# RMSNorm's reciprocal root on GpSimd by a power, and a third phase reordered one tile further ahead

## The chip, the cores and the metric

The kernel runs on the 8 cores of one Trainium2 chip (trn2). Every core runs the same program on its own share of the tokens, and no data passes between cores. The metric is device time in microseconds of the slowest core.

## The reference

One layer of an encoder trunk, with model width 1024 (D), on 16384 prompt tokens and 8 short sequences of 32 tokens:

```python
def _rms(x, g):
    y = x32 * lax.rsqrt(jnp.mean(x32 * x32, axis=-1, keepdims=True) + EPS) * g
...
    h = _rms(x, g_mix)
    z = h @ w_in
...
    x = x + jnp.concatenate([a, b], axis=-1) @ w_out
    f = jax.nn.relu(_rms(x, g_mlp) @ w_up)
    x = x + (f * f) @ w_down
    x = x + (p @ w_ple) * jax.nn.sigmoid(_rms(x, g_ple) @ w_ple_gate)
...
    y_prompt = _rms(xp, g_final)
```

The four uses of `_rms` are what the change is about: before the mixer, before the MLP, before the gate, and at the end. `a` and `b` are a gated convolution and a trailing mean with a small linear map.

## The kernel before

**Tiles.** A core holds 2048 prompt tokens and one sample sequence of 32 tokens in SBUF for the whole run (`xr`). `MAIN` lists five tiles: p0 to p3 with 512 tokens each, as 4 sub-tiles of 128 rows, and `smp` with 32 rows. A halo tile of 16 rows runs ahead of them in phase 1 only.

**Phases.** Phase 1 (to about 315 us) is the mixer. Phase 2 (to about 837 us) is the MLP in 8 blocks of 512 hidden columns; each block runs over the five tiles. Phase 3 (from 837 us) is the gated residual from `p` and the final norm with the store of the result. A barrier stands between phases.

**How the order is set.** `Prog` is a small scheduler written by hand. `pg.op` appends an operation to its engine's list and works out from the slots it reads and writes which semaphores it must wait for. Each engine then runs its own list strictly in that order, so the order of the Python calls sets the order in every queue. Transfers are put on SP's queue or on POOL's.

**The norm.** `nstage_a` (L237) is the row-wise half. ACT makes one `Square` with a row sum for each sub-tile (L243). Then ACT makes `Sqrt` of the mean plus eps for all sub-tiles at once (L246), a 128x4 operation. DVE makes the reciprocal (L249), and DVE then scales the rows, one instruction for each sub-tile (L251). `nstage_b` (L256) turns the result round: PE transposes 8 blocks into one of two PSUM banks (L264), and ACT copies each bank to SBUF (L272), four times for a tile.

**Phase 3.** `load_p` issues a tile's `p` on POOL's queue. `nst3_a` and `nst3_b` are the two halves of the norm. `ple_stage` transposes `p` on PE (L650), copies it on ACT into the single buffer `pT` (L654), and then runs eight groups for a tile (two for `smp`). A group is 2 matmuls of `p` (L660) into bank 2 or 3, 8 gate matmuls (L664) into bank 4 or 5, the sigmoid on ACT (L668), the product on DVE (L670), which frees the bank of L660, and the addition to `xr` on POOL (L673). There are two banks of each kind, so group 2 of a tile can't start on PE before the product of group 0 has been read. `final_stage` makes the squares on ACT (L683), `Sqrt` on ACT (L686), the reciprocal on DVE (L688), and for each sub-tile a scaling on DVE into one of two `ytile` buffers (L691) and a store on SP's queue (L700). The third scaling of a tile waits for the first store.

The buffers `hb3` (scaled rows) and `pT` are single; `hT3` (turned rows) and `pb` (`p`) are double. The loop at the end of phase 3 is:

```python
        load_p(0, MAIN[0])
        nst3_a(0, MAIN[0]); nst3_b(0, MAIN[0])
        for i, tile in enumerate(MAIN):
            if i + 1 < len(MAIN):
                load_p(i + 1, MAIN[i + 1])
                nst3_a(i + 1, MAIN[i + 1])
            ple_stage(i, tile)
            if i + 1 < len(MAIN):
                nst3_b(i + 1, MAIN[i + 1])
            if i >= 1:
                final_stage(i - 1, MAIN[i - 1])
        final_stage(len(MAIN) - 1, MAIN[-1])
```

In phase 2, `n2a` is the row-wise half and is called in block 0 only. `load_w2` issues a block's weights on POOL's queue.

Of the kernel before, what the change touches and what calls it, by code (L numbers as in the profile page):

```python
# [7 lines left out]
AF = mybir.ActivationFunctionType  # L8
ALU = mybir.AluOpType

NCORES = 8
D = 1024
# [7 lines left out]
EPS = 1e-6  # L20
# [159 lines left out]
def build_program():  # L180
# [24 lines left out]
    pg = Prog(nc)  # L205

    def vf32(off, n):
        return arena[:, off // 4: off // 4 + n]
# [7 lines left out]
    pers = Bump(0, ARENA_BYTES)  # L216
    o = pers.take(17 * 4096); xr = vf32(o, 17 * 1024).rearrange("p (s d) -> p s d", s=17)
    o = pers.take(256); identb = vbf(o, 128)
    o = pers.take(512); identf = vf32(o, 128)
    o = pers.take(64); ccol = vf32(o, 16)  # L220
    o = pers.take(64); epsc = vf32(o, 1)
    o = pers.take(256); invc = vf32(o, 64).rearrange("p (g n) -> p g n", g=4)
    o = pers.take(3 * 2 * 32); stat = vf32(o, 48)
    o = pers.take(4096); gbc_a = vf32(o, 1024)
    o = pers.take(8192); up_b0 = vbf(o, 4096).rearrange("p (k n) -> p k n", k=8)
# [4 lines left out]
    MAIN = TILES[1:]  # L230
# [6 lines left out]
    def nstage_a(tile, gbc, gkey, junk, hb, hbk="hb"):  # L237
        name, ntok, nsub, rows, xs0 = tile
        k = statflip[0]; statflip[0] ^= 1
        ssq = stat[:, k * 24: k * 24 + 8]; std = stat[:, k * 24 + 8: k * 24 + 16]; rstd = stat[:, k * 24 + 16: k * 24 + 24]  # L240
        skey = ("stat", k)
        for s in range(nsub):
            pg.op("act", lambda e, s=s: e.activation(out=junk[:rows, :], in_=xr[:rows, xs0 + s, :], func=AF.Square,  # L243
                                                     accum_out=ssq[:rows, s:s + 1]),
                  reads=[xkey(xs0 + s)], writes=[("junk",), skey])
        pg.op("act", lambda e: e.activation(out=std[:rows, 0:nsub], in_=ssq[:rows, 0:nsub], func=AF.Sqrt,  # L246
                                            bias=epsc[:rows, :], scale=1.0 / D),
              reads=[skey, ("const",)], writes=[skey])
        pg.op("dve", lambda e: e.reciprocal(out=rstd[:rows, 0:nsub], in_=std[:rows, 0:nsub]), reads=[skey], writes=[skey])  # L249
        for s in range(nsub):  # L250
            pg.op("dve", lambda e, s=s: e.scalar_tensor_tensor(out=hb[:rows, s, :], in0=xr[:rows, xs0 + s, :],  # L251
                                                               scalar=rstd[:rows, s:s + 1], in1=gbc[:rows, :],
                                                               op0=ALU.mult, op1=ALU.mult),
                  reads=[xkey(xs0 + s), skey, gkey], writes=[(hbk, s)])
# [20 lines left out]

    def setup_consts(crow):
        pg.op("pool", lambda e: e.memset(epsc, EPS), writes=[("const",)])
        pg.op("pool", lambda e: e.iota(identf, pattern=[[1, 128]], base=0, channel_multiplier=-1,
                                       allow_small_or_imprecise_dtypes=True), writes=[("identf",)])
        pg.op("dve", lambda e: e.tensor_scalar(out=identf, in0=identf, scalar1=0.0, scalar2=None, op0=ALU.is_equal),  # L280
              reads=[("identf",)], writes=[("identf",)])
        pg.op("dve", lambda e: e.tensor_copy(out=identb, in_=identf), reads=[("identf",)], writes=[("const",)])
        pg.dma("sp", lambda e: e.dma_start(out=invc, in_=invcnt.rearrange("p (g n) -> p g n", g=4)), writes=[("invc",)])
        pg.dma("sp", lambda e: e.dma_start(out=crow[0:12, :], in_=w_conv.rearrange("k (c p) -> (k c) p", p=128)),
               writes=[("crow",)])
        pg.dma("sp", lambda e: e.dma_start(out=crow[12:16, :], in_=pool_scale.rearrange("(c p) -> c p", p=128)),
               writes=[("crow",)])
        pg.op("pe", lambda e: e.transpose(out=PS[7][:, 0:16], in_=crow[0:16, :], identity=identf[0:16, 0:16]),
              reads=[("crow",), ("identf",)], writes=[("ps", 7)])
        pg.op("dve", lambda e: e.tensor_copy(out=ccol, in_=PS[7][:, 0:16]), reads=[("ps", 7)], writes=[("ccol",)])  # L290
# [5 lines left out]
    o = r1.take(2048); junk1 = vbf(o, 1024)  # L296
# [314 lines left out]
    if STOP_AFTER_PHASE >= 3:  # L611
# [14 lines left out]
        def load_p(i, tile):  # L626
            name, ntok, nsub, rows, xs0 = tile
            if name == "smp":
                pg.dma("pool", lambda e: e.dma_start(out=pb[0:NSAMP, i % 2, 0, :], in_=psm[:, :]), writes=[("pb", i % 2)])
            else:  # L630
                t = int(name[1:])
                pg.dma("pool", lambda e, t=t: e.dma_start(out=pb[:, i % 2, :, :],
                                                          in_=pp[TS * t:TS * (t + 1), :].rearrange("(s p) n -> p s n", p=128)),
                       writes=[("pb", i % 2)])

        def nst3_a(i, tile):
            nstage_a(tile, gbc_a, ("gbc_a",), junk3, hb3)

        def nst3_b(i, tile):
            nstage_b(tile, hb3, hT3[:, i % 2, :, :], ("hT3", i % 2), (0, 1), split_evac=False)  # L640

        yrot = [0]; srot = [0]

        def ple_stage(i, tile):
            name, ntok, nsub, rows, xs0 = tile
            tv = ps_bf(6)
            fns = []
            for s in range(nsub):
                for k in range(2):
# [3 lines left out]
            pg.op("pe", fns, reads=[("pb", i % 2), ("const",)], writes=[("ps", 6)])  # L653
            pg.op("act", lambda e: e.activation(out=pT[:, :, 0:ntok], in_=tv[:, :, 0:ntok], func=AF.Copy),  # L654
                  reads=[("ps", 6)], writes=[("pT",)])
            for s in range(nsub):
                for hf in range(2):
                    q = srot[0] % 2; srot[0] += 1
# [18 lines left out]
        def final_stage(i, tile):  # L677
# [4 lines left out]
            for s in range(nsub):  # L682
                pg.op("act", lambda e, s=s: e.activation(out=junk3[:rows, :], in_=xr[:rows, xs0 + s, :], func=AF.Square,  # L683
                                                         accum_out=ssq[:rows, s:s + 1]),
                      reads=[xkey(xs0 + s)], writes=[("junk",), skey])
            pg.op("act", lambda e: e.activation(out=std[:rows, 0:nsub], in_=ssq[:rows, 0:nsub], func=AF.Sqrt,  # L686
                                                bias=epsc[:rows, :], scale=1.0 / D), reads=[skey, ("const",)], writes=[skey])
            pg.op("dve", lambda e: e.reciprocal(out=rstd[:rows, 0:nsub], in_=std[:rows, 0:nsub]), reads=[skey], writes=[skey])  # L688
            for s in range(nsub):
                ys = yrot[0] % 2; yrot[0] += 1  # L690
                pg.op("dve", lambda e, s=s, ys=ys: e.scalar_tensor_tensor(out=ytile[:rows, ys, :], in0=xr[:rows, xs0 + s, :],  # L691
# [6 lines left out]
                else:  # L698
                    r0 = (xs0 + s) * 128
                    pg.dma("sp", lambda e, ys=ys, r0=r0: e.dma_start(out=y_p[r0:r0 + 128, :], in_=ytile[:, ys, :]),  # L700
                           reads=[("ytile", ys)], store=True)

        load_p(0, MAIN[0])
        nst3_a(0, MAIN[0]); nst3_b(0, MAIN[0])
        for i, tile in enumerate(MAIN):
            if i + 1 < len(MAIN):
                load_p(i + 1, MAIN[i + 1])
                nst3_a(i + 1, MAIN[i + 1])
            ple_stage(i, tile)
            if i + 1 < len(MAIN):  # L710
                nst3_b(i + 1, MAIN[i + 1])
            if i >= 1:
                final_stage(i - 1, MAIN[i - 1])
        final_stage(len(MAIN) - 1, MAIN[-1])

    if STOP_AFTER_PHASE < 3:
        for t in range(4):
# [60 lines left out]
```

How the kernel before makes its waits and increments, by code:

```python
            def body(e):  # L149
                for waits, fns, inc in self.ops[engname]:
                    for sid, val in waits:
                        e.wait_ge(so[sid], val)
                    last = None
                    for f in fns:
                        last = f(e)
                    if inc is not None and last is not None:
                        last.then_inc(so[inc[0]], inc[1])
```

## Time and profile before

| | |
|---|---|
| median of 2 runs | 1023.43 us (1023.24 to 1023.63) |
| the profiled execution | 1024.56 us |
| its span on the slowest core (core 6), first to last instruction | 1023.0 us |
| spans of the eight cores | 1015.5 to 1023.0 us |
| mean granted TensorE clock of the cores | 0.917 to 0.922 of full speed |
| busy: PE, DVE, ACT, POOL | 77%, 48%, 28%, 16% of the span |
| phase 3 | 837 us to 1023 us |

The profiled execution takes 1.56 us more than its span, and 1.13 us more than the median of the runs. Times in the trace are counted from the span's start. A row of the timeline gives start, length, engine, line, operation, and in square brackets how long the engine had sat idle before it and what released it. Granted clock 1.00 is 2.4 GHz and 0.50 is 1.2 GHz.

### The profile page before, as it was taken

How to read it: one execution, taken by the hardware profiler on the slowest of the kernel's cores; microseconds unless marked ns; L12 is line 12 of the kernel's file. 1: busy time of each engine (PE TensorE's matmuls, PEld its weight loads, DVE VectorE, ACT ScalarE, POOL GpSimd, SP SyncE). 2: the span in 40 equal slices, each digit the busy share in tenths (PEclk: the TensorE clock that was granted, in tenths of full speed). 3: DMA queues.
4: the chain of work that ended last, by engine and by line, in shares of the span. 5: the costliest groups of instructions: out<-in, count | busy, mean ns of one | idle time of the engine just before them, and what ended most of it. 6: DMA issues, size and time to landing. Idle time of an engine off the chain costs nothing.

```text
span 1023.0 us, 12663 instructions; the slowest of 8 cores (1015.5 to 1023.0 us)
## 1 busy us (share of the span) xinstructions
PE 792.5 (77%) x4127; PEld 369.4 (36%) x4199; DVE 494.4 (48%) x708; ACT 289.7 (28%) x503; POOL 163.9 (16%) x171
## 2 busy tenths in 40 slices
PE   0039798888873758999999999999999965585562
PEld 0024343434341324444444444444444432332220
DVE  0028374552632454656565566656555654225334
ACT  1052231413113633111211111121112124545543
POOL 2008172543310000000000000000000000341230
PEclk9999998999876879999999999999999995896786
DMA  8994000000006100272205032220400021002104
GB/s 198 246 187 64 1 1 1 0 1 1 1 3 106 20 1 0 43 123 39 46 1 83 1 46 38 43 42 11 72 1 1 1 49 15 11 11 83 58 25 169
DMA packets 27237, 47.04 MB, mean 46 GB/s; under 512 B 1651, under 2 KB 16035, under 8 KB 27174
## 3 DMA queue, kind: packets, MB, share of 16 engines
q0 software_dynamic: 21776, 26.89, 17.2%
q1 hardware_dynamic: 5398, 19.35, 5.7%
q8 instruction: 35, 0.57, 0.2%
q14 instruction: 28, 0.23, 0.1%
HBM read 64.53 MB, written 8.59 MB: 71 GB/s over the span
## 4 chain that ended last, share of the span: by engine, by line
PE 68%; ACT 10%; DVE 9%; DMA 7%; issue 5%; POOL 0%; DVEq 0%; ACTq 0%; SPq 0%; POOLq 0%
PE ps L566 23%; PE ps L550 21%; PE ps L347 8%; PE ps L447 7%; PE ps L664 6%; DMA arena<-w_in 5%; ACT arena L272 4%; ACT arena L243 3%; DVE arena L410 3%; DVE arena L251 3%; PE ps L660 2%; PE ps L264 1%; ACT arena L683 1%; DVE arena L406 1%; DVE arena L401 1%
## 5 line engine op out<-in xcount | busy, mean ns | idle before, releaser
L566 PE MATMUL ps<-arena 128*128 128x512 bf16 (+1 forms) x1066 | 242.6, 383 | 12.6 <-DVE arena L571 11.2
L550 PE MATMUL ps<-arena 128*128 128x512 bf16 (+1 forms) x1254 | 236.5, 341 | 5.9 <-ACT arena L272 3.4
L571 DVE TENSOR_TENSOR arena<-arena,ps 128x512 f32<-128x512 f32 (+1 forms) x272 | 184.4, 686 | 37.9 <-PE ps L566 25.8
L555 ACT ACTIVATE arena<-ps 128x512 f32<-128x512 f32 (+1 forms) x160 | 82.7, 517 | 382.7 <-PE ps L550 368.6
L557 DVE TENSOR_TENSOR arena<-arena 128x512 bf16<-128x512 f32 (+1 forms) x160 | 93.8, 591 | 147.6 <-ACT arena L555 147.3
L347 PE MATMUL ps<-arena 128*128 128x512 bf16 (+2 forms) x724 | 125.2, 328 | 51.4 <-DMA arena<-w_in 37.6
L566 PEld LDWEIGHTS ps<-arena 128*128 128x128 bf16 (+1 forms) x1088 | 105.4, 98 | 141.6 <-issue 24.4
L550 PEld LDWEIGHTS ps<-arena 128*128 128x128 bf16 x1280 | 108.5, 98 | 131.4 <-issue 13.0
L347 PEld LDWEIGHTS ps<-arena 128*128 128x128 bf16 x736 | 57.7, 102 | 117.5 <-issue 63.9
L264 PE MATMUL ps<-arena 128*128 128x128 bf16 (+2 forms) x416 | 35.5, 240 | 66.3 <-DVE arena L251 47.3
L272 ACT ACTIVATE arena<-ps 128x1024 bf16<-128x1024 bf16 (+2 forms) x64 | 52.5, 821 | 94.9 <-PE ps L264 91.3
L363 POOL TENSOR_TENSOR arena<-arena 128x512 f32<-128x512 f32 (+7 forms) x50 | 53.8, 1075 | 142.9 <-ACT arena L375 137.9
L447 PE MATMUL ps<-arena 128*128 128x512 bf16 (+1 forms) x268 | 69.3, 424 | 6.2 <-ACT arena L425 6.0
L664 PE MATMUL ps<-arena 128*128 128x512 bf16 (+1 forms) x272 | 73.3, 418 | 0.0
L251 DVE SCALAR_TENSOR_TENSOR arena<-arena 128x1024 bf16<-128x1024 f32 (+2 forms) x52 | 69.0, 1383 | 3.4 <-DVE arena L249 1.2
L673 POOL TENSOR_TENSOR arena<-arena 128x512 f32<-128x512 f32 (+1 forms) x34 | 43.1, 1268 | 121.8 <-DVE arena L670 103.5
L660 PE MATMUL ps<-arena 128*128 128x512 bf16 (+1 forms) x60 | 21.4, 431 | 50.6 <-ACT arena L654 30.4
L243 ACT ACTIVATE arena<-arena 128x1024 bf16<-128x1024 f32 (+2 forms) x52 | 54.8, 1054 | 14.6 <-DVE arena L571 9.3
L249 DVE RECIPROCAL arena<-arena 128x4 f32<-128x4 f32 (+2 forms) x16 | 2.7, 170 | 114.2 <-ACT arena L246 114.2
L264 PEld LDWEIGHTS ps<-arena 128*128 128x128 bf16 (+2 forms) x416 | 28.8, 109 | 75.6 <-issue 73.9
L537 POOL DMA_DIRECT2D arena<-w_up x7 | 6.2, 890 | 310.0 <-PE ps L550 310.0
L451 DVE TENSOR_TENSOR arena<-arena,ps 128x512 f32<-128x512 f32 (+1 forms) x34 | 23.3, 687 | 60.2 <-PE ps L447 59.1
(64 smaller groups left out, 378.0 us busy)
## 6 DMA issues: line engine op xcount, KB each, us to landing
arena<-xp SPq DMA_DIRECT2D x4, 2048.0 KB, 23.1
arena<-w_up POOLq DMA_DIRECT2D x8, 1024.0 KB, 9.4
arena<-w_down POOLq DMA_DIRECT2D x8, 1024.0 KB, 9.4
y_p<-arena SPq DMA_DIRECT2D x16, 512.0 KB, 2.7
arena<-w_in POOLq DMA_DIRECT2D x4, 1024.0 KB, 44.7
arena<-w_out POOLq DMA_DIRECT2D x2, 1024.0 KB, 66.5
arena<-w_gate POOLq DMA_DIRECT2D x2, 1024.0 KB, 18.8
arena<-pp POOLq DMA_DIRECT2D x4, 256.0 KB, 5.9
```

What stands on the lines that cost most here:

```text
L243: pg.op("act", lambda e, s=s: e.activation(out=junk[:rows, :], in_=xr[:rows, xs0 + s, :], func=AF.Square, accum_out=ssq[:rows, s:s + 1]), ...
L251: pg.op("dve", lambda e, s=s: e.scalar_tensor_tensor(out=hb[:rows, s, :], in0=xr[:rows, xs0 + s, :], scalar=rstd[:rows, s:s + 1], in1=gbc[ ...
L264: fns.append(lambda e, s=s, c=c, tv=tv: e.transpose(out=tv[:, c % 2, s * 128: s * 128 + rows], in_=hb[:rows, s, c * 128:(c + 1) * 128], id ...
L272: pg.op("act", lambda e, cg=cg, tv=tv: e.activation(out=hT[:, 2 * cg:2 * cg + 2, 0:ntok], in_=tv[:, :, 0:ntok], func=AF.Copy), reads=[("ps ...
L347: fns.append(lambda e, k=k: e.matmul(PS[bank][:, 0:ntok], lhsT=win[:, k, col0:col0 + 128], rhs=hT1[:, k, 0:ntok], start=(k == 0), stop=(k ...
L447: fns.append(lambda e, k=k, ki=ki, s=s, hf=hf, b=b: e.matmul(PS[b][0:rows, :], lhsT=mix[:, k, s * 128:s * 128 + rows], rhs=wout[:, k, hf * ...
L550: fns = [lambda e, k=k, c=c, b=b: e.matmul(PS[b][:, 0:ntok], lhsT=UPB[j % 2][:, k, c * 128:(c + 1) * 128], rhs=h2T[:, k, t0:t0 + ntok], st ...
L555: pg.op("act", lambda e, b=b, rs=rs: e.activation(out=rtmp[:, rs, 0:ntok], in_=PS[b][:, 0:ntok], func=AF.Relu), reads=[("ps", b)], writes= ...
L557: pg.op("dve", lambda e, c=c, rs=rs: e.tensor_tensor(out=fT[:, w % 2, c, 0:ntok], in0=rtmp[:, rs, 0:ntok], in1=rtmp[:, rs, 0:ntok], op=ALU ...
L566: fns = [lambda e, k=k, s=s, hf=hf, b=b: e.matmul(PS[b][0:rows, :], lhsT=fT[:, w % 2, k, s * 128:s * 128 + rows], rhs=DNB[j % 2][:, k, hf ...
L571: pg.op("dve", lambda e, s=s, hf=hf, b=b: e.tensor_tensor(out=xr[:rows, xs0 + s, hf * 512:(hf + 1) * 512], in0=xr[:rows, xs0 + s, hf * 512 ...
L664: fns = [lambda e, k=k, s=s, hf=hf, bg=bg: e.matmul(PS[bg][0:rows, :], lhsT=hT3[:, i % 2, k, s * 128:s * 128 + rows], rhs=wgate[:, k, hf * ...
```

## The change

Two things are done. First, in `nstage_a` and `final_stage` the `Sqrt` on ACT and the reciprocal on DVE are replaced by two small operations on POOL: mean plus eps by a tensor_scalar, and then the power -0.5 by a tensor_tensor against a constant tile `mhalf` filled once with -0.5. This holds for all three phases and the halo. Second, the body of `ple_stage` is cut in two, `ple_pre` (transposing and copying `p`) and `ple_main` (the groups), and the loop of phase 3 is reordered.

```diff
+    o = pers.take(64); mhalf = vf32(o, 8)
...
-        pg.op("act", lambda e: e.activation(out=std[:rows, 0:nsub], in_=ssq[:rows, 0:nsub], func=AF.Sqrt,
-                                            bias=epsc[:rows, :], scale=1.0 / D),
-              reads=[skey, ("const",)], writes=[skey])
-        pg.op("dve", lambda e: e.reciprocal(out=rstd[:rows, 0:nsub], in_=std[:rows, 0:nsub]), reads=[skey], writes=[skey])
+        pg.op("pool", lambda e: e.tensor_scalar(out=std[:rows, 0:nsub], in0=ssq[:rows, 0:nsub], scalar1=1.0 / D, scalar2=EPS,
+                                                op0=ALU.mult, op1=ALU.add), reads=[skey], writes=[skey])
+        pg.op("pool", lambda e: e.tensor_tensor(out=rstd[:rows, 0:nsub], in0=std[:rows, 0:nsub], in1=mhalf[:rows, 0:nsub],
+                                                op=ALU.pow), reads=[skey, ("const",)], writes=[skey])
...
+        pg.op("pool", lambda e: e.memset(mhalf, -0.5), writes=[("const",)])
...
-        def ple_stage(i, tile):
+        def ple_pre(i, tile):
...
+        def ple_main(i, tile):
...
+        nT = len(MAIN)
         load_p(0, MAIN[0])
-        nst3_a(0, MAIN[0]); nst3_b(0, MAIN[0])
+        nst3_a(0, MAIN[0]); nst3_b(0, MAIN[0]); ple_pre(0, MAIN[0])
+        nst3_a(1, MAIN[1])
         for i, tile in enumerate(MAIN):
-            if i + 1 < len(MAIN):
+            if i + 1 < nT:
                 load_p(i + 1, MAIN[i + 1])
-                nst3_a(i + 1, MAIN[i + 1])
-            ple_stage(i, tile)
-            if i + 1 < len(MAIN):
+            ple_main(i, tile)
+            if i + 1 < nT:
                 nst3_b(i + 1, MAIN[i + 1])
+                ple_pre(i + 1, MAIN[i + 1])
             if i >= 1:
                 final_stage(i - 1, MAIN[i - 1])
-        final_stage(len(MAIN) - 1, MAIN[-1])
+            if i + 2 < nT:
+                nst3_a(i + 2, MAIN[i + 2])
+        final_stage(nT - 1, MAIN[-1])
```

`final_stage` has the same replacement of its two lines as `nstage_a`.

## Rows read from the trace of the kernel before

**Rows 1.** Busy time of core 6 in phases 2 and 3.

```profile
core 6: us, PE busy (x) PEld busy (x) DVE busy (x) ACT busy (x) POOL busy (x), PEclk, DMA share, GB/s
318.00:837.00 519.00, 481.15 (x2456) 223.18 (x2504) 296.27 (x454) 117.13 (x215) 11.32 (x14) 0.97 0.22 35
837.00:1023.00 186.00, 98.50 (x502) 46.94 (x510) 67.10 (x79) 94.69 (x147) 46.51 (x39) 0.77 0.19 58
```

**Rows 2.** PE's timeline in phase 3: transposes of tiles 1 to 4, third groups.

```profile
867.32 0.59 PE L660 MATMUL ps<-arena 128*128 128x512 bf16 x2 [0.50 <-DVE arena L670]
...
880.26 1.06 PE L264 MATMUL ps<-arena 128*128 128x128 bf16 x16
...
900.53 0.59 PE L660 MATMUL ps<-arena 128*128 128x512 bf16 x2
...
913.48 1.06 PE L264 MATMUL ps<-arena 128*128 128x128 bf16 x16
...
939.19 0.59 PE L660 MATMUL ps<-arena 128*128 128x512 bf16 x2 [0.65 <-DVE arena L670]
...
952.39 1.06 PE L264 MATMUL ps<-arena 128*128 128x128 bf16 x16
...
973.93 0.59 PE L660 MATMUL ps<-arena 128*128 128x512 bf16 x2 [0.88 <-DVE arena L670]
...
986.98 0.26 PE L264 MATMUL ps<-arena 32*128 32x32 bf16 x4
```

**Rows 3.** ACT's timeline in phase 3.

```profile
842.05 0.19 ACT L243 ACTIVATION_READ_ACCUMULATOR arena<-arena 128x1 f32 x1
...
853.57 1.05 ACT L243 ACTIVATE arena<-arena 128x1024 bf16<-128x1024 f32 x1
...
885.39 1.05 ACT L243 ACTIVATE arena<-arena 128x1024 bf16<-128x1024 f32 x1
...
890.06 0.19 ACT L243 ACTIVATION_READ_ACCUMULATOR arena<-arena 128x1 f32 x1
890.32 1.28 ACT L246 ACT_TABLE_LOAD   x1
...
891.82 1.00 ACT L654 ACTIVATE arena<-ps 128x1024 bf16<-128x1024 bf16 x1
...
989.17 1.05 ACT L683 ACTIVATE arena<-arena 128x1024 bf16<-128x1024 f32 x1
```

**Rows 4.** DVE's timeline, one row of phase 2 and five of phase 3.

```profile
321.30 4.87 DVE L251 SCALAR_TENSOR_TENSOR arena<-arena 128x1024 bf16<-128x1024 f32 x4 [0.70 <-DMA arena<-g_mlp]
...
843.08 4.87 DVE L251 SCALAR_TENSOR_TENSOR arena<-arena 128x1024 bf16<-128x1024 f32 x4 [0.17 <-DMA arena<-g_ple]
...
925.86 2.48 DVE L691 SCALAR_TENSOR_TENSOR arena<-arena 128x1024 f32<-128x1024 f32 x2 [0.17 <-DVE arena L688]
...
932.83 4.87 DVE L251 SCALAR_TENSOR_TENSOR arena<-arena 128x1024 bf16<-128x1024 f32 x4 [0.17 <-PE ps L660]
...
938.35 0.69 DVE L670 TENSOR_TENSOR arena<-ps,arena 128x512 f32<-128x512 f32 x1 [0.65 <-ACT arena L668]
...
1010.74 2.48 DVE L691 SCALAR_TENSOR_TENSOR arena<-arena 128x1024 f32<-128x1024 f32 x2 [0.17 <-DVE arena L688]
```

**Rows 5.** Two stretches of phase 3: PE idle, and after it (columns as Rows 1).

```profile
917.70:932.10 14.40, 0.00 (x0) 0.13 (x2) 4.72 (x5) 12.76 (x21) 0.00 (x0) 0.56 0.34 92
932.10:936.50 4.40, 4.39 (x11) 1.59 (x11) 4.23 (x6) 0.21 (x1) 0.00 (x0) 0.50 0.59 238
```

**Rows 6.** POOL's instructions by line and shape: busy us, mean ns, idle before.

```profile
L673 POOL TENSOR_TENSOR arena<-arena 128x512 f32<-128x512 f32 x32 | 40.6, 1268 | 108.3 <-DVE arena L670 90.1 <-ACT arena L668 17.7
...
L363 POOL TENSOR_TENSOR arena<-arena 128x32 f32<-128x32 f32 x4 | 1.0, 244 | 3.1 <-ACT arena L375 2.7
...
L383 POOL TENSOR_SCALAR arena<-arena 128x32 f32<-128x32 f32 x4 | 0.9, 217 | 0.6 <-POOL arena L363 0.6
```

**Rows 7.** Two transfers on POOL's queue: count, KB each, median us to landing.

```profile
arena<-w_up POOLq DMA_DIRECT2D x8, 1024.0 KB, 9.4
...
arena<-pp POOLq DMA_DIRECT2D x4, 256.0 KB, 5.9
```

More of the change, by code:

```diff
@@ L655, in ple_stage @@
                   reads=[("ps", 6)], writes=[("pT",)])
+        def ple_main(i, tile):
+            name, ntok, nsub, rows, xs0 = tile
             for s in range(nsub):
@@ L685, in final_stage @@
                       reads=[xkey(xs0 + s)], writes=[("junk",), skey])
-            pg.op("act", lambda e: e.activation(out=std[:rows, 0:nsub], in_=ssq[:rows, 0:nsub], func=AF.Sqrt,
-                                                bias=epsc[:rows, :], scale=1.0 / D), reads=[skey, ("const",)], writes=[skey])
-            pg.op("dve", lambda e: e.reciprocal(out=rstd[:rows, 0:nsub], in_=std[:rows, 0:nsub]), reads=[skey], writes=[skey])
+            pg.op("pool", lambda e: e.tensor_scalar(out=std[:rows, 0:nsub], in0=ssq[:rows, 0:nsub], scalar1=1.0 / D, scalar2=EPS,
+                                                    op0=ALU.mult, op1=ALU.add), reads=[skey], writes=[skey])
+            pg.op("pool", lambda e: e.tensor_tensor(out=rstd[:rows, 0:nsub], in0=std[:rows, 0:nsub], in1=mhalf[:rows, 0:nsub],
+                                                    op=ALU.pow), reads=[skey, ("const",)], writes=[skey])
             for s in range(nsub):
```

## The prediction

> **What bounds the kernel now.** I read the busy shares first, then the stretches by phase, then the engines' timelines of phase 3. In phase 2 PE is busy for 481 of 519 us at a granted clock of 0.97: PE is the bound there. In phase 3 it is busy for 98.5 of 186 us at 0.77, and no engine is near full: this phase is a chain handed between engines [rows 1]. The chain shows where a tile begins. PE turns a tile round (at 880.26, 913.48, 952.39, 986.98), and the next third group of matmuls starts at 900.53, 939.19 and 973.93: 20.3, 25.7 and 21.5 us later, though only two groups lie between [rows 2]. In between ACT makes the squares (885.39 to 890.25 for one tile), a table load of 1.28 us and then the copy of `p` (891.82), for which PE waits [rows 3]. DVE scales the final rows (from 925.86), then the next tile's rows (932.83), and only then makes the product that frees a PSUM bank (938.35); the third group follows it [rows 2, 4]. PE idles so long there that its clock falls: 0.56 over the idle 14.4 us, 0.50 over the next 4.4 us, in which 2.2 us worth of work is lost [rows 5].
>
> So the reader should watch one interval: from PE's turning of tile i to the third group of tile i. The six groups behind it run at a steady pace, 12.9 to 13.2 us up to the next turning [rows 2].
>
> **The change part by part.** *The root on POOL.* Before, from the end of the squares (842.24) to the first scaling (843.08) are 0.84 us, holding Sqrt and reciprocal [rows 3, 4]. After, there are three handoffs and two POOL operations. POOL's small tensor_scalar takes 0.22 us, and 0.15 us pass between two of its operations (0.6 us of idle time over 4) [rows 6]; with 0.2 us from ACT to POOL and from POOL to DVE (an estimate near that gap) this is 0.77 us plus the power. No row shows a power on POOL. Below it can't be: an addition of that instruction's kind takes 0.24 us on 32 columns, and this one has 4. Above I take the addition on 512 columns, 1.27 us [rows 6]. I choose 0.5 us, twice the small addition, which it is nearest to in size. Then the path is 1.27 us, 0.43 us longer than before, and each microsecond of power costs one wherever this is on the path.
>
> The Trainium skill (GPSIMD Engine Reference, section on instruction dispatch) says that the first call of freshly loaded code pays about 6 us that no instruction shows. No row here shows it; paid once on the path it would make 6 us more, and paid each time it is a rival below.
>
> *Table loads.* Square and Copy run after a sigmoid without a load, and only the Sqrt at 890.32 asks for one [rows 3]. So of ten loads in phase 3 (five for sigmoid, four for the final Sqrt, this one) one stays, and ACT loses nine of 1.28 us. The Trainium skill (ScalarE: Activation LUTs, section "What ACT_TABLE_LOAD costs") adds a drain of 1.38 us to each load, 2.66 us in all. The trace doesn't: the load ends at 891.60, and after the tiny Sqrt the copy starts at 891.82 [rows 3].
>
> *The new order, tile by tile.* The copy of `p` now stands right behind the copies of the turned tile, so PE may start two groups early. But their products stand on DVE behind the scalings, and these behind the squares, which now come after the copy. The third group waits as before. Call the interval from the end of the `p` copy to the third group the gate. With one norm ahead it is squares 4.86 (885.39 to 890.25) + 1.27 + scaling 4.87 + product 0.69 + 0.25 for two handoffs (an estimate) = 11.94 us [rows 3, 4]. With a final norm ahead, its scalings with their store wait add 6.97 us (925.86 to 932.83) [rows 4].
>
> - Tile 0: scalings end at 842.24 + 1.27 + 4.87 = 848.38, 0.43 later than before. To the squares of tile 1 there were 853.57 - 847.95 = 5.62 us; the `p` copy (1.00) comes in, so the gate opens at 855.0 and the third group starts at 866.9, 0.4 before the old 867.32 [rows 2 to 4].
> - PE had done both early groups by then and stood idle for several us; I let its clock fall at each gate, as in [rows 5], which costs 2.2 us in the six groups that now start slow (before, the slow stretch lay in the first two). Tile 1 is turned 1.8 us late.
> - Tile 1: 5.13 (880.26 to 885.39) + 1.00 + 11.94 = 18.1 against 20.3; with 2.2 for the clock the turning of tile 2 is again 1.8 us late [rows 2, 3].
> - Tile 2, with final norm 0 ahead: 6.13 + 4.86 + 1.27 + 6.97 + 4.87 + 0.94 = 25.0 against 25.7, + 2.2: 3.3 us late [rows 2 to 4].
> - Tile 3, with final norm 1 and the one-row-block norm of `smp` (1.27, an estimate at a quarter of 4.87): 21.4 against 21.5, + 2.2: tile 4 is turned 5.4 us late, at 992.4 [rows 2 to 4].
> - Tail: to the squares 2.19 us (986.98 to 989.17) and 0.2 for a small `p` copy; then 4.86 + 1.27 + 6.97, two products of 0.69, and on POOL two additions of 1.27 behind the first product, then root and power of final norm 3. Its scaling starts at 1012.4 against 1010.74 [rows 2 to 4, 6]. The table loads that stood here before are what wins back part of the 5.4.
>
> Phase 3 comes out 1.7 us longer, and 8.8 us of that sum are the clock.
>
> *Phases 1 and 2.* Same root, no new order. In phase 2 the first root is hidden: scaling waits 0.70 us more for a transfer (321.30) [rows 4]; four of five count. In phase 1 I count the first tile and half of four others, since DVE there also waits for PE. That makes 7 times 0.43 = 3.0 us.
>
> *POOL's queue.* The two operations stand behind ACT's squares, and POOL waits there in order. In phase 3 the additions behind them need the later products anyway. `load_p` of the next tile moves behind the root, but is needed only after a whole main stage; it lands 5.9 us after issue. In phase 2 the second block's weights move behind the third root, which falls in the first half of a block of 65 us (519 us over 8); they land in 9.4 us [rows 1, 7]. Both cost nothing; if cover failed, they would cost their landing once. SP's stores keep their places; the memset is one small instruction at the start.
>
> Sum: 1024.56 + 1.7 + 3.0 = 1029.3 for the profiled execution; the median lay 1.13 below it, so 1028. A power at 0.24 us takes off 0.26 x 14 = 3.6 us (7 roots on the path in phase 3, 7 outside); at 1.27 it adds 10.8.
>
> **The rivals.** *The clock holds.* PE now works in two bursts a tile, and the gate's idle time may be too short or too late for the clock to fall. Then four times 2.2 us go: 1019. For: in the idle stretch the clock was still up for part of the time (a mean of 0.56 is above 0.50). Against: the gate leaves PE 5 to 14 us idle [rows 5].
>
> *The power is slow.* This ends on the other side. On POOL a power may be a routine per element rather than one instruction. At 2.5 us the 14 places cost 28 us: 1056. It decides from 1.6 us on, where the sum passes 1044. For: nothing in the trace shows a power cheap. Against: four elements a row, and other small operations cost 0.2 us [rows 6]. In its worst form each power fetches code anew: by the skill's 6 us, an estimate of 84 us more.
>
> *The removed loads pay in full.* If ACT and not DVE sets the gate, nine loads of 1.28 us go: 1012 [rows 3]. By the skill's 2.66 us it would be 999. Against: the product waits behind DVE's scalings [rows 4].
>
> **How the numbers follow.** Forecast (power up to 1.6 us, clock falls): 0.60, 1028. Clock holds: 0.22, 1019. Slow power: 0.15. Loads in full: 0.03. The range goes from 1016 (clock holds, power at 0.24) to 1043, just short of where the slow power begins. Two per cent, about what a measurement of this kernel can tell, is 20 us. Slower by that is the slow power, 0.15; faster only the last rival at its better price, 0.02; the rest is 0.83.
>
> **What would show it.** One table load in phase 3; POOL's power under 1 us; the first two groups of a tile done, then PE idle until the product of the first; a clock of 0.50 behind that idle time; tile 4 turned near 992. I am wrong if the third group follows the sigmoid with DVE free, if POOL's power takes over 1.6 us, or if the clock stays at 1.00 through the gate.

## The result, and the profile after

The changed kernel takes 1038.3 us in the median of 11 runs (1036.0 to 1046.2); the kernel before, run beside it on the same chip, takes 1031.6 in the median of 10. Executions in which one die was disturbed are left out of the ratio, so it is not the quotient of these two medians (1.0065): it is 1.0107, with an interval of 1.0063 to 1.0152. That is 11 us of 1023.4. The forecast was 4.7 us slower in a range that reached to 1043: the sign and the range were right, and the forecast size was less than half of what came.

This table is used all the way down. The bounds of a phase are the issues of the loads of `g_mlp` and `g_ple` on SP's queue, and for phase 1 the last wait of PE for `w_in`; each number is the median of the eight cores of the profiled execution, in us.

| kernel | phase 1 | phase 2 | phase 3 | ratio to before, 95% |
|---|---|---|---|---|
| before | 260.4 | 522.2 | 185.4 | |
| after | 261.2 | 529.3 | 190.9 | 1.0063 to 1.0152 |
| root alone (e1) | 260.3 | 528.5 | 180.1 | 0.9960 to 1.0021 |
| order alone (e2) | 261.2 | 522.2 | 187.6 | 0.9987 to 1.0050 |
| after, power twice (e3) | 270.1 | 532.3 | 197.6 | 1.0262 to 1.0367 |
| after, PE kept at work (e4) | 259.8 | 529.3 | 184.4 | 1.0019 to 1.0076 |
| after, norms spread (e5) | 260.4 | 529.3 | 159.7 | 0.9754 to 0.9870 |
| spread, old root in phases 1, 2 (e6) | 260.4 | 522.1 | 158.4 | 0.9673 to 0.9771 |
| before, POOL root in phase 3 (e7) | 261.3 | 522.2 | 178.9 | 0.9915 to 0.9970 |
| spread, old root everywhere (e8) | 261.6 | 522.1 | 169.6 | 0.9825 to 0.9924 |

After against before: 0.8 us in phase 1, 7.1 in phase 2 and 5.5 in phase 3, and 1.5 more before phase 1 begins, where the cores of every kernel differ by 4 to 9 us. That makes 14.9 in this one execution beside the 11 of all runs.

Phases 2 and 3 of the changed kernel, on its slowest core (columns as in [rows 1]):

```profile
core 4: us, PE busy (x) PEld busy (x) DVE busy (x) ACT busy (x) POOL busy (x), PEclk, DMA share, GB/s
318.90:848.20 529.30, 492.55 (x2504) 225.60 (x2504) 295.16 (x448) 118.40 (x214) 19.45 (x27) 0.94 0.23 35
848.20:1039.00 190.80, 103.12 (x510) 47.88 (x510) 65.27 (x69) 78.47 (x127) 59.71 (x59) 0.78 0.19 56
```

In phase 3 ACT lost 16 us of work (94.69 to 78.47) and POOL gained 13 (46.51 to 59.71), and the phase still became longer. PE's mean clock of 0.94 in phase 2 belongs to this core and core 5 alone: on the other six it is 0.96, close to the 0.97 of [rows 1], and five of those take as long for the phase.

What a root costs now is on POOL's lines by shape (busy us, mean ns, idle before):

```profile
L249 POOL TENSOR_TENSOR arena<-arena 128x4 f32<-128x4 f32 x12 | 12.2, 1018 | 1.8
...
L249 POOL TENSOR_TENSOR arena<-arena 16x1 f32<-16x1 f32 x1 | 0.6, 567 | 0.2 <-POOL arena L247 0.2
```

The power on four columns takes 1.02 us, nearly as long as an addition on 512 columns ([rows 6]: 1.27). One column on 16 rows takes 0.57 us, so the price grows with the size. If it is the columns (32 rows take 0.54 us, no more than 16), each of the three others costs some 0.15 us, an estimate from these two widths; an addition needs (1.27 - 0.24) / 480 = 0.002 us for a column [rows 6]. It was the one operation of the change that no row had shown. The whole path, at the first norm of phase 3:

```profile
853.71 0.19 ACT L244 ACTIVATION_READ_ACCUMULATOR arena<-arena 128x1 f32 x1
854.06 0.19 POOL L247 TENSOR_SCALAR arena<-arena 128x4 f32<-128x4 f32 x1 [3.78 <-ACT arena L244]
854.40 1.03 POOL L249 TENSOR_TENSOR arena<-arena 128x4 f32<-128x4 f32 x1
855.61 4.87 DVE L252 SCALAR_TENSOR_TENSOR arena<-arena 128x1024 bf16<-128x1024 f32 x4 [6.73 <-POOL arena L249]
...
906.44 4.88 DVE L252 SCALAR_TENSOR_TENSOR arena<-arena 128x1024 bf16<-128x1024 f32 x4 [10.70 <-POOL arena L249]
911.23 1.28 DVE L675 TENSOR_TENSOR arena<-ps,arena 128x512 f32<-128x512 f32 x2
```

From the end of the squares (853.90) to the first scaling are 1.71 us: 0.16 to POOL, 0.19, a gap of 0.15, 1.03, and 0.18 to DVE. Before they were 0.84 [rows 3, 4]. The last two rows are the scalings for tile 2 and behind them the first product of tile 1, to which the next view leads.

PE's timeline in phase 3 (core 4), to be held beside [rows 2]. A turning is a row of L265, the first two groups of a tile begin with L665 behind it, and the third group is the row of L665 that waits for L675:

```profile
879.17 1.01 PE L665 MATMUL ps<-arena 128*128 128x512 bf16 x2 [7.33 <-DVE arena L675]
...
893.85 1.06 PE L265 MATMUL ps<-arena 128*128 128x128 bf16 x16
...
900.24 1.01 PE L665 MATMUL ps<-arena 128*128 128x512 bf16 x2 [2.20 <-ACT arena L656]
...
912.06 1.01 PE L665 MATMUL ps<-arena 128*128 128x512 bf16 x2 [5.90 <-DVE arena L675]
912.87 3.62 PE L669 MATMUL ps<-arena 128*128 128x512 bf16 x8
...
916.99 1.89 PE L669 MATMUL ps<-arena 128*128 128x512 bf16 x8
...
927.35 1.06 PE L265 MATMUL ps<-arena 128*128 128x128 bf16 x16
...
953.14 1.01 PE L665 MATMUL ps<-arena 128*128 128x512 bf16 x2 [13.22 <-DVE arena L675]
...
968.37 1.06 PE L265 MATMUL ps<-arena 128*128 128x128 bf16 x16
...
990.52 1.01 PE L665 MATMUL ps<-arena 128*128 128x512 bf16 x2 [9.58 <-DVE arena L675]
...
1005.93 0.26 PE L265 MATMUL ps<-arena 32*128 32x32 bf16 x4
```

This is the gate of the prediction. PE turns tile 1 at 893.85, starts the first group 6.4 us later, where it had to wait longer before, and then sits idle for 5.90 us until DVE has made the product, which itself stands behind four scalings (DVE's row at 906.44 above). The clock that fell in the idle time shows in the lengths: 3.62 us for eight matmuls, against 1.89 at the full clock. The stretch around the longest gate, that of tile 2, seen as windows (columns as above):

```profile
939.50:953.10 13.60, 0.41 (x2) 0.00 (x0) 10.54 (x10) 4.46 (x9) 2.27 (x4) 0.67 0.56 174
953.10:957.50 4.40, 4.36 (x11) 1.65 (x12) 0.49 (x1) 0.00 (x0) 2.52 (x2) 0.50 0.01 4
```

PE is idle for 13.2 of 13.6 us, of which DVE works 10.5, and in the next 4.4 us PE runs at 0.50, half speed. Before, the slow stretch lay in the first two groups, where there was time for it [rows 5]; now it lies in the six that lead to the next turning.

### The profile page after: what moved, and what is told of

Same layout as the page of the kernel before. It is cut to its first block, busy times and chain, and to the rows that moved or that the text cites. A ratio compares the mean times of both kernels' runs of the same rounds, so it can differ in the third digit from the quotient of the medians.

```text
span 1039.0 us, 12734 instructions; the slowest of 8 cores (1025.5 to 1039.0 us)
## 1 busy us (share of the span) xinstructions
PE 813.3 (78%) x4199; PEld 373.4 (36%) x4199; DVE 489.2 (47%) x687; ACT 270.1 (26%) x472; POOL 188.2 (18%) x214
## 4 chain that ended last, share of the span: by engine, by line
PE 65%; DVE 11%; ACT 9%; DMA 6%; issue 6%; POOL 2%; DVEq 0%; ACTq 0%; POOLq 0%; SPq 0%
PE ps L568 23%; PE ps L552 21%; PE ps L449 7%; PE ps L349 6%; DVE arena L252 5%; PE ps L669 5%; DMA arena<-w_in 5%; ACT arena L273 3%; ACT arena L244 3%; DVE arena L412 2%; DMA y_p<-arena 2%; PE ps L665 1%; PE ps L265 1%; ACT arena L688 1%; POOL arena L249 1%
## 5 line engine op out<-in xcount | busy, mean ns | idle before, releaser
L568 PE MATMUL ps<-arena 128*128 128x512 bf16 (+1 forms) x1088 | 247.9, 386 | 11.4 <-DVE arena L573 11.4
L552 PE MATMUL ps<-arena 128*128 128x512 bf16 (+1 forms) x1280 | 242.9, 346 | 3.8 <-ACT arena L273 2.6
L349 PE MATMUL ps<-arena 128*128 128x512 bf16 (+2 forms) x736 | 131.3, 337 | 48.9 <-DMA arena<-w_in 32.3
L552 PEld LDWEIGHTS ps<-arena 128*128 128x128 bf16 x1280 | 109.5, 99 | 134.1 <-issue 24.4
L252 DVE SCALAR_TENSOR_TENSOR arena<-arena 128x1024 bf16<-128x1024 f32 (+2 forms) x52 | 71.1, 1425 | 128.3 <-POOL arena L249 128.3
L349 PEld LDWEIGHTS ps<-arena 128*128 128x128 bf16 x736 | 58.9, 103 | 119.9 <-issue 76.8
L265 PE MATMUL ps<-arena 128*128 128x128 bf16 (+2 forms) x416 | 36.1, 242 | 65.2 <-DVE arena L252 47.2
L669 PE MATMUL ps<-arena 128*128 128x512 bf16 (+1 forms) x272 | 76.1, 431 | 0.0
L449 PE MATMUL ps<-arena 128*128 128x512 bf16 (+1 forms) x272 | 68.1, 418 | 5.8 <-ACT arena L427 5.8
L665 PE MATMUL ps<-arena 128*128 128x512 bf16 (+1 forms) x68 | 24.0, 442 | 44.8 <-DVE arena L675 36.0
L265 PEld LDWEIGHTS ps<-arena 128*128 128x128 bf16 (+2 forms) x416 | 29.3, 110 | 75.1 <-issue 73.6
L365 POOL TENSOR_TENSOR arena<-arena 128x512 f32<-128x512 f32 (+7 forms) x50 | 52.6, 1051 | 10.5 <-ACT arena L377 5.1
L247 POOL TENSOR_SCALAR arena<-arena 128x4 f32<-128x4 f32 (+2 forms) x16 | 3.0, 190 | 248.2 <-ACT arena L244 248.1
## 6 DMA issues: line engine op xcount, KB each, us to landing
arena<-w_down POOLq DMA_DIRECT2D x8, 1024.0 KB, 10.8
```

What stands on the lines that cost most here:

```text
L265: fns.append(lambda e, s=s, c=c, tv=tv: e.transpose(out=tv[:, c % 2, s * 128: s * 128 + rows], in_=hb[:rows, s, c * 128:(c + 1) * 128], id ...
L349: fns.append(lambda e, k=k: e.matmul(PS[bank][:, 0:ntok], lhsT=win[:, k, col0:col0 + 128], rhs=hT1[:, k, 0:ntok], start=(k == 0), stop=(k ...
L449: fns.append(lambda e, k=k, ki=ki, s=s, hf=hf, b=b: e.matmul(PS[b][0:rows, :], lhsT=mix[:, k, s * 128:s * 128 + rows], rhs=wout[:, k, hf * ...
L552: fns = [lambda e, k=k, c=c, b=b: e.matmul(PS[b][:, 0:ntok], lhsT=UPB[j % 2][:, k, c * 128:(c + 1) * 128], rhs=h2T[:, k, t0:t0 + ntok], st ...
L568: fns = [lambda e, k=k, s=s, hf=hf, b=b: e.matmul(PS[b][0:rows, :], lhsT=fT[:, w % 2, k, s * 128:s * 128 + rows], rhs=DNB[j % 2][:, k, hf ...
L669: fns = [lambda e, k=k, s=s, hf=hf, bg=bg: e.matmul(PS[bg][0:rows, :], lhsT=hT3[:, i % 2, k, s * 128:s * 128 + rows], rhs=wgate[:, k, hf * ...
```

## The experiments

Two theories stood at the beginning. *Gate and clock:* the third group still waits for DVE's product behind the scalings, the early groups gain nothing, and PE's clock falls in front of the six groups that count; the rest of the loss is the longer root. *Rival:* the root is the whole loss, wherever it stands, and the order is neutral.

**Root alone (e1).** The kernel before, with the two POOL operations in both norms and the old order of phase 3.

```diff
-        pg.op("act", lambda e: e.activation(out=std[:rows, 0:nsub], in_=ssq[:rows, 0:nsub], func=AF.Sqrt,
...
+        pg.op("pool", lambda e: e.tensor_tensor(out=rstd[:rows, 0:nsub], in0=std[:rows, 0:nsub], in1=mhalf[:rows, 0:nsub],
+                                                op=ALU.pow), reads=[skey, ("const",)], writes=[skey])
```

> The old order of phase 3 with the root on POOL in all phases. By core, the median lengths are 260.4, 522.2 and 185.4 us for phases 1, 2 and 3 before the change, and 261.1, 529.3 and 190.9 us after it. Theory (in phases 1 and 2 the whole loss is the root's longer handover on POOL; in phase 3 the new order is what loses, as it leaves PE idle at the gate with its clock falling, and the root there is paid for by the nine table loads that go): phase 2 at 528 to 530 as after the change, phase 3 shorter than before, 179 to 183 (replayed with the durations of the changed kernel: 5.2 us shorter). In all 1 to 4 us slower than before. Rival (the root on POOL loses in every phase, the order nothing): phase 3 at 189 to 192.

**Order alone (e2).** The changed kernel with `Sqrt` on ACT and the reciprocal on DVE again, the reverse of those lines.

> The new order of phase 3 with Sqrt on ACT and the reciprocal on DVE as before. Theory (phases 1 and 2 lose by the root alone): phases 1 and 2 as before, 260 and 522; phase 3 loses by the order, 186 to 190 (replayed: 2.3 us longer than before), with the table loads back at ten. In all 1 to 4 us slower than before. Rival (the root on POOL loses in every phase, the order gains a little as the copy of p comes early): phase 3 at 182 to 184.5.

Measured: root alone 528.5 us in phase 2 and 180.1 in phase 3; order alone 522.2 and 187.6. So phase 2's 7 us come with the root. Over all runs neither half alone differs from before by more than the runs can tell (0.9991 and 1.0019); for root alone 1 to 4 us more had been expected. In phase 3 the root is a gain of 5.3 us in the old order, and a loss of 3.3 in the new one (190.9 against 187.6). The two halves would add up to 182.3 if they were independent; together they take 190.9. PE's timeline of root alone (core 2) shows why:

```profile
889.62 1.06 PE L265 MATMUL ps<-arena 128*128 128x128 bf16 x16
...
900.77 1.01 PE L662 MATMUL ps<-arena 128*128 128x512 bf16 x2 [6.95 <-ACT arena L656]
904.99 0.99 PE L662 MATMUL ps<-arena 128*128 128x512 bf16 x2
907.55 0.59 PE L662 MATMUL ps<-arena 128*128 128x512 bf16 x2
...
920.50 1.06 PE L265 MATMUL ps<-arena 128*128 128x128 bf16 x16
...
980.74 0.59 PE L662 MATMUL ps<-arena 128*128 128x512 bf16 x2 [1.06 <-DVE arena L672]
```

Here the copy of `p` stands behind the squares, and PE waits for it *before* the first group. Its two slow groups then run while DVE scales, and the third group (907.55) comes without a wait and at the full clock. (Tile 2 is the exception: its third group waits 3.21 us here too, and runs slow.) From turning to third group 17.9 us pass, in the changed kernel 18.2 (893.85 to 912.06): the early start won nothing. From the third group to the next turning 12.95 us pass here and 15.29 there. In order of the tiles 0 to 3:

| us | tile 0 | tile 1 | tile 2 | tile 3 | sum |
|---|---|---|---|---|---|
| turning to third group, root alone | 18.46 | 17.93 | 25.44 | 20.16 | |
| the same, after | 18.55 | 18.21 | 25.79 | 22.15 | +2.7 |
| third group to next turning, root alone | 12.95 | 12.95 | 14.64 | 13.04 | |
| the same, after | 14.68 | 15.29 | 15.23 | 15.41 | +7.0 |

On these two cores phase 3 takes 180.5 and 189.9 us. The rows hold 9.7 us of difference, and the tail behind tile 4 gives 0.4 back, which makes the 9.4 between them to within 0.1; in the medians of all cores the two sums are 2.3 and 8.7, against 10.8. Most of it lies behind the gate, where only the clock differs. Of the 2.7, tile 3 has 2.0: the copy of `p` (1.02 us) now stands ahead of the squares there, and DVE's last final scaling waits 0.93 us for another store. The rival, an order that is neutral, falls. In order alone the loads are back:

```profile
L673 ACT ACT_TABLE_LOAD x5 | 6.4, 1283 | 0.1
L691 ACT ACT_TABLE_LOAD x4 | 5.1, 1283 | 0.3
...
L247 ACT ACT_TABLE_LOAD x1 | 1.3, 1283 | 0.1
```

These are 10 loads in phase 3, 12.8 us, and its gates are about as long as those of the changed kernel. PE's third groups:

```profile
906.85 1.01 PE L665 MATMUL ps<-arena 128*128 128x512 bf16 x2 [6.14 <-DVE arena L675]
...
947.94 1.01 PE L665 MATMUL ps<-arena 128*128 128x512 bf16 x2 [13.25 <-DVE arena L675]
```

The waits are 6.14 and 13.25 us with the loads and 5.90 and 13.22 without. In this order taking the loads away gains next to nothing at the gates: what it wins is spent on the longer root, and the wait that ends last is DVE's. The 3.3 us lie elsewhere, in the medians of all cores 0.6 at the first norm, 1.1 behind the gates and 1.6 in the tail behind tile 4.

**PE kept at work (e4).** If the 7 us are the clock, matmuls that nobody needs, put in front of the third group, must bring them back. Their results go to a free bank and are not read.

```diff
+                    if s == 1 and hf == 0:
+                        pg.op("pe", [lambda e: e.matmul(PS[7][:, :], lhsT=wple[:, 0, 0:128], rhs=wgate[:, 0, 0:512],
+                                                        start=True, stop=True) for _ in range(WARM[i])],
```

> The changed kernel with 30, 24, 58 and 40 extra matmuls of 128x512 on PE in front of the third group of tiles 0 to 3, into a PSUM bank that nothing reads, so that PE is busy while it waits for the product. Theory (a slow clock behind each gate costs about 2.2 us, four times): granted clock 1.00 behind the gates and phase 3 at 181 to 184, so 7 to 9 us faster than the changed kernel. Rival (the third groups are late for another reason, and the slow stretch is hidden or small): phase 3 at 189 to 192, or longer where the extra matmuls push the groups back.

Measured: phase 3 184.4, which is 6.5 us less than in the changed kernel, a little under the expected 7 to 9; in time 1033.1 us, 1.0048 of before. PE's timeline (core 4):

```profile
907.02 0.59 PE L671 MATMUL ps<-arena 128*128 128x512 bf16 x2 [2.16 <-DVE arena L681]
907.46 3.37 PE L675 MATMUL ps<-arena 128*128 128x512 bf16 x8
...
947.54 0.59 PE L671 MATMUL ps<-arena 128*128 128x512 bf16 x2 [0.80 <-DVE arena L681]
947.97 1.89 PE L675 MATMUL ps<-arena 128*128 128x512 bf16 x8
```

Where the idle time was filled to within 0.80 us the third group runs at the full clock (1.89); where 2.16 us were left, eight matmuls still took 3.37 (and 3.57 behind the last gate). On this core the four stretches behind the third groups are 5.35 us shorter than in the changed kernel, where they had grown by 8.5; the two slow groups, 1.5 and 1.7 us over 1.89, are what the gain lacks. The third groups themselves come no earlier (0.4 us later in sum from their turnings), so it is the clock that was won back. The length of the wait alone does not tell which clock follows: waits of 2.20 us ahead of a tile's first group were followed by eight matmuls in 1.89 us at 895.64 and in 3.28 at 928.78.

**The power twice (e3).** Its price on the path, measured by doubling it: a second power into an unused slot ahead of each one.

```diff
+        pg.op("pool", lambda e: e.tensor_tensor(out=scr[:rows, 0:nsub], in0=std[:rows, 0:nsub], in1=mhalf[:rows, 0:nsub],
+                                                op=ALU.pow), reads=[skey, ("const",)], writes=[("scr",)])
```

> The changed kernel with each power made twice (the first into a tile that nothing reads). This adds 1.02 + 0.15 = 1.17 us to each root. Theory (the root lies on the path at 5 places in phase 2, 7 in phase 3 and at most 2 in phase 1): phase 2 at 534 to 537, phase 3 at 198 to 201, in all 13 to 17 us slower than the changed kernel. Rival (POOL's root is covered and the loss of phase 2 comes from something else, such as the weights of the second block being issued later): under 4 us in all.

Measured against the changed kernel: 8.9 us more in phase 1, 3.0 in phase 2, 6.7 in phase 3, 18.6 in the three phases, where 13 to 17 were expected, and distributed otherwise. POOL's timeline shows the second power as 1.16 us with its gap, and PE's timeline (both of core 1) shows what phase 1 adds to it:

```profile
133.76 1.02 POOL L250 TENSOR_TENSOR arena<-arena 128x4 f32<-128x4 f32 x1
134.92 1.01 POOL L252 TENSOR_TENSOR arena<-arena 128x4 f32<-128x4 f32 x1
...
222.93 16.80 PE L452 MATMUL ps<-arena 128*128 128x512 bf16 x64 [1.28 <-ACT arena L430]
```

The same 64 matmuls in the changed kernel, also core 1:

```profile
223.81 13.97 PE L449 MATMUL ps<-arena 128*128 128x512 bf16 x64 [1.27 <-ACT arena L427]
```

They take 2.8 us longer with the same wait ahead of them, so in this group the clock was lower; that the longer root made it fall is not shown. Over the whole of phase 1 the mean granted clock of this core is no lower (0.93, in the changed kernel 0.92). Nor do the 8.9 us come from all cores alike: three of them (1 to 3) take 6.2 us more than in the changed kernel, and two (6 and 7) run phase 1 at a mean clock under 0.85 and take 17 to 19 us more. In phase 2 the clock worked the other way. On core 1 the scalings of the first four tiles come 1.16, 2.31, 3.46 and 4.61 us later than in the changed kernel, 1.15 us for each root, but behind them two groups of 20 matmuls took 5.97 and 6.16 us where they had taken 7.13 and 7.43. So the power is on the path in all three phases; how the 8.9 us of phase 1 divide between delay and clock this run doesn't tell, and that stays open.

**The POOL root in phase 3 alone, old order (e7).** If root and order are separate matters, the best use of the root in the old order is in phase 3 only, where it removes loads.

> The kernel before with the root on POOL in phase 3 alone, in the old order. Theory (in phase 3 nine table loads off ACT are worth more than the root's 0.87 us of longer handover, and phases 1 and 2 are as before): 260, 522 and 180 us, 4 to 6 us faster than before. Rival (the gain of phase 3 seen with the root alone came from phases 1 and 2 arriving differently): phase 3 at 184 to 186.

Measured: phase 2 back at 522.2, phase 3 at 178.9, and 1021.0 us, 0.9943 of before with an interval under 1, some 6 us faster. As expected.

**Norms spread over the groups (e5, e6, e8).** If the gate is the block of squares and scalings that ACT and DVE carry out in one go, it goes when these are handed out one by one between the groups. In e5 each of the first four groups of a tile is followed by one square of the next tile's norm, and each of the last four by one scaling; the final norm of the tile before is spread too.

```diff
+            def hook(g, i=i, nxt=nxt, fin=fin, prv=prv):
+                if nxt is not None:
+                    n, sq, root, scale = nxt
+                    if g < n:
+                        sq(g)
+                    if g == 3:
+                        root()
+                    if 4 <= g < 4 + n:
+                        scale(g - 4)
```

> The changed kernel (root on POOL everywhere) with phase 3 reordered so that nothing stands in front of a tile's products: behind each of the eight groups of a tile stand one square and one scaling, the squares and scalings of the next tile's norm behind groups 0 to 3 and 4 to 7, the final norm of the tile before spread over groups 4 to 7 (squares) and 0 to 3 of the following tile (scalings). Theory (the third group waits for DVE, whose queue holds eight scalings behind eight squares; ACT and DVE have room for them inside the eight groups, 1.85 and 1.97 us in a group of 2.16): no gate is left, PE runs the eight groups of a tile in 17.3 to 20 us, the clock stays at 1.00 within them, and phase 3 takes 135 to 150 us instead of 190.9; phases 1 and 2 as in the changed kernel (261 and 529). In all 35 to 50 us faster than before. Rival (ACT is what the tile waits for, or POOL's additions and roots): phase 3 stays above 165.

e6 is the same with `Sqrt` and reciprocal back in `nstage_a` (phases 1 and 2, and the first tile of phase 3) and four `ytile` buffers in place of two.

> As the spread kernel, but with Sqrt on ACT and the reciprocal on DVE in phases 1 and 2 as before the change (the root on POOL in phase 3's spread part only), and four buffers for the final rows instead of two. Theory (in phases 1 and 2 the root on POOL is a pure loss): phase 2 at 522 again, phase 1 at 260, phase 3 as in the spread kernel or up to 5 us shorter at its tail; 7 to 13 us faster than the spread kernel, 42 to 60 us faster than before. Rival (phase 2 lost its 7 us through something else): phase 2 stays at 528 to 530.

e8 is e6 with `Sqrt` and reciprocal in the spread norms too.

> As the previous spread kernel (four buffers, Sqrt on ACT in phases 1 and 2), but Sqrt on ACT and the reciprocal on DVE in phase 3 too, so that table loads come back, four for each full tile (to Sqrt and back, twice), 5.1 us of ACT a tile. Theory (the schedule is what gains; ACT has 17.3 - 14.8 = 2.5 us of room in a tile, so the loads show by some 3 us for three tiles): phase 3 5 to 14 us longer than with the root on POOL. Rival (loads are hidden by the slack): under 3 us longer.

Measured: e5 159.7 us in phase 3, 31 less than in the changed kernel, though 10 more than the upper end that I had expected; in all it takes 1007.9 us, 0.9812 of before, so some 19 us less and not 35 to 50. e6 takes 998.6 us, 0.9722 of before, and is the fastest kernel of the study; it is 9 us faster than e5, as expected (7.2 of it in phase 2), but some 28 us faster than before and not 42 to 60. In e8 phase 3 is 169.6, 11.2 longer: 16 table loads stand there instead of one, so in this order they count. The cores differ, though, from 165.8 to 175.3 us, the long ones at a mean clock of 0.77 to 0.80 and the short ones at 0.84, and what part is the loads and what the clock was not separated. The gate is gone in e6; what PE waits for on core 4, from 835 to 1000 us:

```profile
PE ps L265 <- DVE arena L252: 11.7, 1, 11.7
PE ps L265 <- DVE arena L704: 10.0, 3, 3.4
PE ps L665 <- ACT arena L656: 7.6, 5, 1.9
PE ps L665 <- DVE arena L675: 7.5, 5, 2.2
```

The first is the beginning of the phase, which all the kernels have. The third is the copy of `p`, and the other two are a scaling and a product that came late. A stretch of its timeline shows why they do:

```profile
873.49 1.26 POOL L678 TENSOR_TENSOR arena<-arena 128x512 f32<-128x512 f32 x1
873.61 2.22 DVE L704 SCALAR_TENSOR_TENSOR arena<-arena 128x1024 bf16<-128x1024 f32 x1 [0.90 <-POOL arena L699]
...
876.35 1.27 DVE L704 SCALAR_TENSOR_TENSOR arena<-arena 128x1024 bf16<-128x1024 f32 x1
...
876.92 6.24 POOL L678 TENSOR_TENSOR arena<-arena 128x512 f32<-128x512 f32 x3 [2.18 <-DVE arena L675]
...
878.15 1.69 DVE L704 SCALAR_TENSOR_TENSOR arena<-arena 128x1024 bf16<-128x1024 f32 x1
...
880.55 1.49 DVE L704 SCALAR_TENSOR_TENSOR arena<-arena 128x1024 bf16<-128x1024 f32 x1
...
882.18 1.05 PE L265 MATMUL ps<-arena 128*128 128x128 bf16 x16 [3.29 <-DVE arena L704]
...
889.23 3.62 PE L669 MATMUL ps<-arena 128*128 128x512 bf16 x8
```

A scaling that starts 0.12 us after an addition on POOL takes 2.22 us instead of some 1.25, and three additions take 6.24 us, 2.08 each, instead of 1.27. PE waits 3.29 us at the turning, and the next tile begins at the slow clock (3.62). Both I had left out of the sum for the spread kernels. How much each of the two takes of the 10 us was not tried separately.

## Why the prediction was right or wrong

**The chain and the gate: right.** The third group follows DVE's product, behind the scalings, with PE idle for 5.90 to 13.22 us. Counted from the end of the first tile's squares (842.24 before, 853.90 after), the turnings of tiles 1 to 4 and the end of the span moved as follows.

| us later than before | tile 1 | tile 2 | tile 3 | tile 4 | end |
|---|---|---|---|---|---|
| predicted | 1.8 | 1.8 | 3.3 | 5.4 | 1.7 |
| measured | 1.9 | 2.2 | 4.3 | 7.3 | 4.3 |

**The clock in phase 3: right.** Predicted was 2.2 us at each of four gates, 8.8. From the third group to the next turning 12.94, 12.95, 13.20 and 13.05 us passed before [rows 2] and 14.68, 15.29, 15.23 and 15.41 after, on core 4: 8.5 more. That core has the least of the eight, and the median is 10.1. Keeping PE at work brought 6.5 us of phase 3 back. The rival in which the clock holds is out by both.

**The power: the mis-sized term.** "I choose 0.5 us, twice the small addition, which it is nearest to in size" is the step that failed. It takes 1.02 us, over the 1 us that stood among the signs too, and the path 1.71 instead of 1.27, while the handoffs and the tensor_scalar came out within 0.05 us of their terms. The choice went by the addition's price at a small width, and the power grows far faster with its size (by some 0.15 us a column against 0.002, both estimates). In that the rival of the slow power, with its price for each element, was nearer; its size was not. The bounds, 0.24 to 1.27, held it. With the 14 places of the sum the 0.44 us missing are 6.2 us, and 1028 becomes 1034.2; the ratio of the runs puts the changed kernel at 1.0107 times 1023.4, 1034.4. That the total over the runs comes out with this one term is partly luck. By phases the corrected sum is 2.6, 3.5 and 4.8 us, and measured were 0.8, 7.1 and 5.5: too much in phase 1 stands against too little in phase 2. The three phases of the profiled execution hold 13.4 us, 2.5 more than the corrected 10.9, about the size of a clock term that the next part names.

**Phases 1 and 2: wrongly shared.** In phase 2 I let four of five roots count, since the first scaling waits for `g_mlp` on core 6. There it does come only 0.35 us later, but not all cores have that wait: on core 1 all five count, and the scalings of the five tiles come 0.88, 1.72, 2.65, 3.61 and 4.49 us later than before, counted from the load of `g_mlp`. And there is a clock term in phase 2 that I had only in phase 3. Block 0 on core 1, after:

```profile
403.74 7.43 PE L568 MATMUL ps<-arena 128*128 128x512 bf16 x20 [3.07 <-DVE arena L573]
```

The same group before, on the same core:

```profile
394.08 4.48 PE L566 MATMUL ps<-arena 128*128 128x512 bf16 x20 [2.68 <-DVE arena L571]
```

PE had idled 0.4 us longer, and 20 matmuls took 2.95 us more. On core 0 of the changed kernel the group kept its 4.48 us behind the same 3.07 us of idle time, and its phase 2 is 525.5 us long where core 1 has 529.3. So of the 7.5 us on core 1 the roots have 4.5 and this group's clock 2.95; behind the turning of `smp` in block 0 the rest of phase 2 is as long as before (427.5 us). In phase 1 it was 0.8 us in the median where I had 1.3.

**The table loads: too cautious, and without effect here.** I left one load in phase 3; the whole kernel has one, at its start (core 1):

```profile
L244 ACT ACT_TABLE_LOAD x1 | 1.3, 1283 | 9.1 <-DMA arena<-xh 9.1
```

That the loads would not pay in the new order was right, for the reason given (the product waits behind DVE's scalings). What the prediction never asked is what they would pay in the old order: 5.3 us (e1) or 6.5 (e7), with the longer root already taken off. Had the two halves been summed apart, the order would have stood out as the half that loses.

**POOL's queue: right.** The second block's weights are issued on core 1 at 357.04 instead of 312.21, and PE waits for none. The slow power at 2.5 us is out at 1.02, and so is its worst form. The Trainium skill (GPSIMD Engine Reference, section on instruction dispatch) has the first call of freshly loaded code pay about 6 us: here the first power of the run, on 16 rows, takes 0.57 us and its scaling starts 1.31 us after the squares, so no such cost is on this path.

## What to carry to other kernels

An operation that is moved to another engine is worth the stall that it removes only if that stall ends last, so sum each half of a change alone before summing both: here the root gained 5 us in phase 3 in the old order and lost 3 in the new one. Work put ahead of a wait gains nothing as long as the wait itself stays, and on PE it can lose, because the idle time then lies in front of the work that counts and that work runs at half the clock. The way to shorten such a gate is to hand out the block behind which it waits in pieces (e6), and a price that no row shows can't be read from the width of another function: here a power on four columns cost four times an addition on 32.

## What was not expected of the hardware

The power on POOL takes 0.57 us (16x1), 0.54 (32x1) and 1.02 (128x4), so its price grows with its size far faster than an addition's, by the columns as it seems; no run has four columns on few rows. Beside a final scaling on DVE one column took up to 1.51 us. The sets of functions overlap more than I had read from the trace: without `Sqrt`, squares, copies, relu and sigmoid run on one table load in the whole kernel.

DVE's scalings and POOL's additions get into each other's way. In e6 the additions take 1.72 us in the mean, where they take 1.27 in the changed kernel:

```profile
L678 POOL TENSOR_TENSOR arena<-arena 128x512 f32<-128x512 f32 x32 | 54.9, 1720 | 66.1 <-DVE arena L675 60.0 <-ACT arena L692 5.0 <-POOL arena L678 0.2
```

In the changed kernel, where no scaling stands between the additions of a tile:

```profile
L678 POOL TENSOR_TENSOR arena<-arena 128x512 f32<-128x512 f32 x32 | 40.5, 1265 | 58.7 <-DVE arena L675 58.1
```

The scaling at 873.61 in the stretch above ran into an addition that ended at 874.75, 1.14 us later; of its 2.22 us this leaves 1.08 for itself. The Trainium skill (SBUF — State Buffer, section "Who interferes with whom") has the two engines share one pair of ports as an exclusive lock, which agrees: the later one waits for the whole of the other. The last rows of the stretch show it from the other side: the scaling ends at 882.04, and the third addition, begun at 881.10, ends at 883.16, 1.12 us later.

And the clock's price is not tied to long stalls: in block 0 of phase 2 an idle time of 3.07 us was followed by the slow clock on core 1 and by the full clock on core 0, so a group there can cost 2.95 us or nothing in the same execution.
